# A mixture-of-experts loop: each pair's scatter placed between the gate and the up product, the first pair's left out, the last pair's activation and down product in halves

### What is the reference?

```python
def moe_ffn(h, router_w, router_b, w_gate, b_gate, w_up, b_up, w_down, b_down):
    ...                                   # top 4 of 32 logits, softmax over the 4
    def expert_block(args):
        xblk, e = args
        gt = jnp.minimum(xblk @ w_gate[e] + b_gate[e], SWIGLU_LIMIT)
        up = jnp.clip(xblk @ w_up[e] + b_up[e], -SWIGLU_LIMIT, SWIGLU_LIMIT)
        hid = (up + 1.0) * (gt * jax.nn.sigmoid(SWIGLU_ALPHA * gt))
        return hid @ w_down[e] + b_down[e]
    ...
    y = jax.ops.segment_sum(yb * slot_gate[:, None].astype(yb.dtype), slot_tok, num_segments=T + 1)[:T]
```

### What does the change do?

For all pairs but the first, the six scatter products and VectorE's additions move from between the up and the down product to between the gate and the up product. The first pair has none. In the last pair four of the six stand between gate and up, and two behind the up product; there VectorE works the activation out in two halves of 512 columns, and TensorE transposes the second half between the first and the second half of the down product. The shared banks are counted anew. The first turn is written out ahead of the loop.

```diff
+def aux_use(pair_half, k, first, final):
+    l = 13 * pair_half + k
+    if first:
+        return l - 6
+    return l - 3 if final and k >= 9 else l
...
@@ TensorE
                             for c in range(c0, c0 + CPM, 2):
+                                if final and bias == 2:
+                                    if c > c0:
+                                        pe.wait_ge(hid_act, pair + 2)
+                                        turn_hidden(1)
+                                    hidden_half_taken((c - c0) // 2)
...
                         product(0, 0, xgT, 0)
+                        pe.wait_ge(y_act, pair + 1)
+                        if not (first and half == 0):
+                            scatter_before(range(0, 4) if final else range(0, 6))
                         pe.wait_ge(up_act, pair + 1)
                         product(CPM, 2, xgT, 1)
-                        if not final:
+                        if final:
+                            scatter_before(range(4, 6))
+                            pe.wait_ge(hid_act, pair + 1)
+                            turn_hidden(0)
+                        else:
                             pe.wait_ge(pair_sel, pair + 2)
                             pe.wait_ge(low, NT)
-                            gather(0, aux)
-                        pe.wait_ge(y_act, pair + 1)
-                        pe.wait_ge(v_mark, VM["ybuf_zero"])
-                        for t, (t0, n) in enumerate(TILES):
-                            for hf in range(2):
-                                ps, sm_ = aux(2 + 2 * t + hf)
-                                mm(ps[0:n, :], SgT[1 - half][:, t, 0:n], ybuf[:, hf * 512:(hf + 1) * 512],
-                                   start=True, stop=True).then_inc(sm_, 1)
-                        pe.wait_ge(hid_act, pair + 1)
-                        turn(8, aux, ubuf)
-                        if final:
-                            for b, m in ((6, 11), (7, 10)):
-                                pe.wait_ge(drained[b], base[b] + i * 13 + m)
-                        else:
-                            ps, sm_ = aux(10)
+                            gather(6, aux)
+                            ps, sm_ = aux(8)
                             for t in range(NT):
                                 ins = tr(ps[:, t * P:(t + 1) * P], Sgat[:, t, :])
                             ins.then_inc(sm_, 1)
+                            pe.wait_ge(hid_act, pair + 1)
+                            turn(9, aux, ubuf)
                             turn(11, aux, xg)
                         product(2 * CPM, 4, hidT, 2)
...
-            turns(0, MID)
+            turn_body(0, first=True)
+            turns(1, MID)
...
@@ VectorE
+                        if not (first and half == 0):
+                            add_rows(range(0, 4) if final else range(0, 6))
+
                         dve.wait_ge(chunk_used, i * (2 * TURN) + 2 * (half * CPP + CPM))
...
                         dve.wait_ge(chunk_used, i * (2 * TURN) + 2 * (half * CPP + 2 * CPM))
+                        if final:
+                            dve.wait_ge(sig_act, pair + 1)
+                            for hf in range(2):
+                                cs = slice(hf * 512, (hf + 1) * 512)
+                                lstep(v.tensor_scalar(ubuf[:, cs], PS[:, 2 + hf, :], LIMIT, -LIMIT, ALU.min, ALU.max))
+                                lstep(v.scalar_tensor_tensor(out=ubuf[:, cs], in0=ubuf[:, cs], scalar=1.0, in1=gbuf[:, cs],
+                                                             op0=ALU.add, op1=ALU.mult))
+                                lmark(v.tensor_tensor(ubuf[:, cs], ubuf[:, cs], sbuf_[:, cs], ALU.mult), hid_act, pair + 1 + hf)
+                            add_rows(range(4, 6))
+                            break
...
-                        for t, (t0, n) in enumerate(TILES):
-                            for hf in range(2):
-                                k = 2 + 2 * t + hf
-                                xs = x3[0:n, t, hf * 512:(hf + 1) * 512]
-                                aux(k, v.tensor_tensor, xs, auxbank(k)[0:n, :], xs, ALU.add)
-                        if final:
-                            break
```

More of the change, by code:

```diff
@@ L343, in trunk_kernel @@
             + ["kS2", "kd", "os0", "rs0", "os2", "rs2", "os1", "rs1", "x20", "S2", "x22", "S0", "r0", "r2", "sel0", "m80", "x21a", "sse", "sel2", "m82",
-               "x21b", "ssel02", "r1", "sel1", "m81", "ssel1", "sgat", "ybuf_zero", "table"]
+               "x21b", "ssel02", "r1", "sel1", "m81", "ssel1", "sgat", "table"]
             + [f"moe{t}" for t in range(NT)] + [f"h3{t}" for t in range(NT)]
@@ L431, in trunk_kernel @@
         for b in (6, 7):
-            fills[b] += 13 * TURNS - (2 if b == 6 else 3)
+            fills[b] += 13 * TURNS - (2 if b == 6 else 3) - 3
         for t in range(NT):
@@ L492, in ov_chunk, with aux_base @@
             return w[:, r:r + 4 * P, :].rearrange("a (p k) f -> p (a k) f", p=P)
+        def aux_base(b, first):
+            return base[b] if first else base[b] - 3
         block = ctx.enter_context(nc.Block())
@@ L926, in _, with turn_body @@
             copy(SgT[0][:, :, :], bank("sgt")[:, 0:384].rearrange("p (t s) -> p t s", t=NT), "sgt")
-            def turn_body(i, last=False):
+            def turn_body(i, first=False, last=False):
                 for half in range(2):
@@ L937, in aux @@
                     def aux(k, out, width=512):
-                        l = 13 * half + k - (2 if final else 0)
+                        l = aux_use(half, k, first, final)
                         b, m = 6 + l % 2, l // 2
-                        act.wait_ge(filled[b], base[b] + 1 + m + i * 13)
-                        lstep(a.activation(out, PS[:, b, 0:width], ACT.Copy), drained[b], base[b] + 1 + m + i * 13)
+                        done = aux_base(b, first) + 1 + m + i * 13
+                        act.wait_ge(filled[b], done)
+                        lstep(a.activation(out, PS[:, b, 0:width], ACT.Copy), drained[b], done)
                     act.wait_ge(g_act, i * 2 + half + 2)
@@ L945, in turn_body @@
                     if not final:
[L946 to L949, removed]
-                    if not final:
-                        aux(10, SgT[1 - half].rearrange("p t s -> p (t s)"), 384)
+                        aux(6, xg[:, 0:512])
+                        aux(7, xg[:, 512:1024])
+                        aux(8, SgT[1 - half].rearrange("p t s -> p (t s)"), 384)
+                    aux(9, hidf[:, 0:512])
+                    aux(10, hidf[:, 512:1024])
                     act.wait_ge(chunk_used, i * (2 * TURN) + 2 * (half + 1) * CPP)
@@ L1452, in _, with turn_body @@
                 pe.nop().then_inc(s, 1)
-            def turn_body(i, n_ov=None, last=False):
+            def turn_body(i, n_ov=None, first=False, last=False):
                 if True:
@@ L1461, in aux, with scatter_before, hidden_half_taken, turn_hidden @@
                         def aux(k):
-                            l = 13 * half + k - (2 if final else 0)
+                            l = aux_use(half, k, first, final)
                             b, m = 6 + l % 2, l // 2
-                            pe.wait_ge(drained[b], base[b] + m + i * 13)
+                            pe.wait_ge(drained[b], aux_base(b, first) + m + i * 13)
                             return PS[:, b, :], filled[b]
+                        def scatter_before(ks):
+                            for k in ks:
+                                t, hf = k // 2, k % 2
+                                n = TILES[t][1]
+                                ps, sm_ = aux(k)
+                                mm(ps[0:n, :], SgT[1 - half][:, t, 0:n], ybuf[:, hf * 512:(hf + 1) * 512],
+                                   start=True, stop=True).then_inc(sm_, 1)
+                        def hidden_half_taken(hf):
+                            l = aux_use(half, 9 + hf, first, final)
+                            pe.wait_ge(drained[6 + l % 2], aux_base(6 + l % 2, first) + l // 2 + 1 + i * 13)
+                        def turn_hidden(hf):
+                            ps, sm_ = aux(9 + hf)
+                            for k in range(4):
+                                c1 = hf * RPP * P
+                                ins = tr(ps[:, k * P:(k + 1) * P], ubuf[:, c1 + k:c1 + RPP * P:RPP])
+                            ins.then_inc(sm_, 1)
                         def product(c0, b0, lhs, bias):
@@ L1494, in turn_body @@
                         pe.wait_ge(pair_sel, pair + 1)
-                        pe.wait_ge(drained[6], base[6] + i * 13 + 7 * half)
-                        pe.wait_ge(drained[7], base[7] + i * 13 + 6 * half)
+                        for b in (6, 7):
+                            pe.wait_ge(drained[b], aux_base(b, first) + i * 13 + half * ((4 if b == 6 else 3) if first
+                                                                                       else (7 if b == 6 else 6)))
```

(24 more changed lines are left out.)

### What does the profiler show before the change?

The page is one execution under the profiler, slowest core; times in us unless marked ns, Lnnn a source line. Parts: engine busy times, 40 slices in busy tenths (PEclk is TensorE's granted clock), DMA queues, the critical chain, the costliest instruction groups (busy, mean ns, idle before and its releaser), DMA issues.

```text
span 1261.3 us, 14555 instructions
## 1 busy us (share of the span) xinstructions
PE 1185.3 (94%) x5565; PEld 509.3 (40%) x5580; DVE 379.4 (30%) x727; ACT 197.3 (16%) x351; POOL 34.7 (3%) x112
## 2 busy tenths in 40 slices
PE   6999789999999999999999979999999999999896
PEld 4667685453333333333333323333333333332242
DVE  3751676475031221313030303031221313020233
ACT  2433421222001101100100000000100100000034
POOL 4003001000000000000000000000000000000000
PEclk9999899989999999999999989999999999999998
DMA  8931202758999999999999999999999999999901
GB/s 304 342 122 67 90 1 62 245 245 366 400 427 429 428 429 429 429 428 429 428 429 429 426 428 418 410 429 427 430 427 430 428 428 428 428 427 425 401 3 42
DMA packets 49315, 434.96 MB, mean 345 GB/s; under 512 B 6632, under 2 KB 13685, under 8 KB 23665
## 3 DMA queue, kind: packets, MB, share of 16 engines
q1 hardware_dynamic: 42873, 430.75, 82.1%
q10 hardware_dynamic: 6400, 3.66, 1.1%
HBM read 429.54 MB, written 4.11 MB: 344 GB/s over the span
## 4 chain that ended last, share of the span: by engine, by line
PE 75%; DMA 15%; DVE 4%; issue 2%; ACT 2%; ACTq 1%; SPq 0%; DVEq 0%; PEldq 0%
PE ps L1486 38%; DMA ring<-in_w_up 15%; PE ps L1121 7%; PE ps L1516 7%; PE ps L1397 5%; PE ps L1052 4%; PE ps L1200 3%; PE ps L1306 2%; PE ps L1290 2%; PE ps L1470 1%; PE ps L1421 1%; ACTq L856 1%; ACT q_region L941 1%; PE ps L1642 1%; PE ps L1633 1%
## 5 line engine op out<-in xcount | busy, mean ns | idle before, releaser
L1486 PE MATMUL ps<-ring,ht_region 128*64 128x512 f32 (+1 forms) x2176 | 452.5, 598 | 14.6 <-DMA ring<-in_w_up 14.6
L1486 PEld LDWEIGHTS ps<-ring,ht_region 128*64 128x64 f32 (+1 forms) x2176 | 147.0, 135 | 305.8 <-issue 305.8
L1486 PE MATMUL ps<-ring,q_region 128*64 128x512 f32 (+1 forms) x1088 | 223.2, 594 | 0.0
L2123 DVE TENSOR_SCALAR q_region<-ps 128x1024 f32<-128x1024 f32 x16 | 19.6, 1225 | 378.3 <-PE ps L1486 378.1
L1486 PEld LDWEIGHTS ps<-ring,q_region 128*64 128x64 f32 (+1 forms) x1088 | 71.7, 134 | 144.2 <-issue 144.2
L1516 PE MATMUL ps<-u_region,h_region 128*128 128x512 f32 (+1 forms) x192 | 93.6, 621 | 2.8 <-DVE x_resid L2110 2.8
L1121 PE MATMUL ps<-ht_region,ring 128*128 128x320 f32 x320 | 92.0, 447 | 0.9 <-PE ps L1121 0.9
L2131 DVE TENSOR_SCALAR q_region<-ps 128x1024 f32<-128x1024 f32 x16 | 19.6, 1225 | 206.8 <-PE ps L1486 206.7
L2110 DVE TENSOR_TENSOR x_resid<-ps,x_resid 128x512 f32<-128x512 f32 (+1 forms) x96 | 66.1, 688 | 39.0 <-PE ps L1516 37.1
L1121 PEld LDWEIGHTS ps<-ht_region,ring 128*128 128x128 f32 x320 | 61.9, 196 | 29.7 <-issue 6.8
L941 ACT ACTIVATE ht_region<-ps 128x512 f32<-128x512 f32 x30 | 17.9, 598 | 237.5 <-PE ps L1397 237.5
(11 more groups left out here) (426 smaller groups left out, 836.5 us busy)
## 6 DMA issues: line engine op xcount, KB each, us to landing
ring<-in_w_gate SPq DMA_DIRECT2D x64, 2048.0 KB, 26.2
ring<-in_w_up SPq DMA_DIRECT2D x64, 2048.0 KB, 17.5
ring<-in_w_down SPq DMA_DIRECT2D x56, 2048.0 KB, 21.6
ring<-in_w_down SPq DMA_DIRECT2D x16, 1024.0 KB, 14.2
ring<-in_w_in SPq DMA_DIRECT2D x5, 2048.0 KB, 18.2
ring<-in_w_out SPq DMA_DIRECT2D x2, 2048.0 KB, 12.1
ring<-in_w_ple_gate SPq DMA_DIRECT2D x1, 4096.0 KB, 24.6
x_resid<-in_x_prompt SPq DMA_DIRECT2D x4, 512.0 KB, 4.1
```

The source lines that it names most:

```text
L1486: ins = mm(PS[s0_:s0_ + width, b0 + hf, :], lhs[:, k, s0_:s0_ + width], w[a_][:, kk, hf * 512:(hf + 1) * 512], start=False, stop=(k == KT ...
```

### What were the times without the change?

| what | value |
|---|---|
| time, median of 3 runs | 1267.84 us |
| the profiled execution: time, span | 1262.98 us, 1261.3 us |
| TensorE (PE) busy | 1185.3 us (94%) |
| VectorE (DVE) busy, ScalarE (ACT) busy | 379.4 us (30%), 197.3 us (16%) |
| DMA: bytes read, rate from 380 to 480 us | 429.54 MB, 429 GB/s |
| three products of all pairs, L1486 | 675.7 us busy, 14.6 us idle before them, waiting for `w_up` |
| one addition to the residual, L2110, 128x512 | mean 688 ns |
| one product of a pair, L1486 | 13.95 us |
| chain that ended last, by engine | PE 75%, DMA 15%, DVE 4% |

### What did the forecast say?

The prediction took the weight transfers, at 429 GB/s, to bound the expert loop. Its terms, -5.9, -0.8 and -3 us, sum to -9.7 us, taken as 9: 1258.8 us, range 1253 to 1264.

### What happened to the run time?

Change in run time: -1.0%.

The changed kernel takes 1255.85 us, the median of 4 runs (1253.40 to 1257.17), beside 1269.09 us, also of 4 runs, for the kernel before: ratio 0.9896, 95% interval 0.9849 to 0.9942. Timed again later beside the kernel before, it took 1256.78 against 1266.62 us: 0.9930 (0.9903 to 0.9956). So the medians fell by 13.2 us the first time and by 9.8 us the second. The profiled execution took 1253.40 us, its span is 1251.7 us, 9.6 us under the 1261.3 us of before; the traces explain these 9.6 us.

The account below looks back on a forecast made before the run.

Parts of the forecast that it names:

- The first pair's scatter of zeros: First pair, ahead of the down product: without this scatter, slots come free and the weight stream moves 5.9 us earlier.
- A second, smaller stop of the transfers: Weight stream at 780 us: a hole of 0.06 of 20 us may shrink as TensorE's pause is split, -0.8 us.
- the two terms: Weight stream: -5.9 us from the first pair's scatter left out and -0.8 us from the hole at 780 us.
- moving a scatter inside the loop frees no time by itself: Expert loop: a moved scatter counts only where the weight transfers stall, and behind their end; elsewhere it gains nothing.
- The feared 1.5 us a pair: Every pair: shorter chain of bank uses and VectorE's earlier additions adding over 1.5 us would make TensorE the limit.
- The last pair's four scatter products: Last pair, between gate and up: hidden, as TensorE starts each pair up to 5 us earlier against the weights' arrivals.
- together -3 us: Behind the last up product: gap to the down product from 11.5 to about 7.2 us, +1.5 us inside that product.
- The rival, TensorE becoming the limit at 1275 us: Every pair: TensorE 1 us over the limit would give 1275 us; chance of slower by over 0.5%: 0.05.

### Why was the prediction right, and where it missed?

- **The measured outcome**, 0.990 to 0.993 of before, comes mainly from the expert weights arriving without a stop in the first pair: the scatter of zeros no longer stands ahead of the down product that frees the buffers. From the first gate product to the second half of the last up product it takes 5.3 to 6.7 us less than the 898.4 us of before. The transfers bound the loop, at 429 GB/s before and 428 GB/s after from 380 to 480 us. The Trainium skill, "DMA: Bandwidth & Descriptors", Specifications, gives 435 GB/s as the ceiling into SBUF; the trace's 428 to 429 GB/s lies just under it, and by that page's figure an estimate of what is left to the stream is 1 to 2%. The predicted fall was 9 us, to 1258.8 us; the profiled spans fell by 9.6 us (1261.3 to 1251.7), the medians by 13.2 us to 1255.85 us and, timed again, by 9.8 us. The part of the 13.2 us beyond the spans is explained by no trace.

- **The first pair's scatter of zeros, predicted at 5.9 us because its removal frees the slots of the weight ring earlier: right in mechanism, a little large in size.** The DMA engines' share from 310 to 320 us rose from 0.39 to 0.98. With that scatter left out alone the kernel was 0.9958 of before (4.9 us by the medians), and the stretch from the first gate product to the second half of the last up product was 5.2 us shorter.

- **A second, smaller stop of the transfers, 1.2 us near 780 us, was predicted to shrink by 0.8 us: right in direction, its size not resolved.** The DMA share there rose from 0.94 to 1.01 with the whole change and stayed at 0.94 with the first scatter left out alone, so it closes with the scatters moved. That it does so because TensorE's pause comes in two parts was argued and not tested. The stream ended 6.7 us earlier in the changed kernel's first profile, just the sum of the two terms, but 5.3 us earlier in its second, hardly more than the 5.2 us with the scatter left out alone; that the sum fits so well is luck.

- **What the prediction did not see is that leaving out the first scatter and moving the others need each other.** It priced the zero scatter by its own 5.94 us. With it put back at the new place, between the first pair's gate and up products, the kernel took 1.0081 of before. VectorE is still making the overflow table and splitting the gathered rows when the first gate product ends, TensorE waits 10.98 us for an addition that frees a bank, and the transfers stand still. Leaving that scatter out is worth about 18 us with the others moved and 5 us with the others in their old place. With every scatter moved and none left out the kernel took 1.0089 of before, no less.

- **That moving a scatter inside the loop frees no time by itself: right.** A pair's work on TensorE even grew a little, from 56.2 to 56.7 us (one down product to the next in the early pairs: 308.71 to 364.95, then 301.81 to 358.47). The waits for copies out of the two shared banks, 0.51 and 0.27 us ahead of transpositions where before there was one of 0.20 us, are the greater part of it. The 58.7 us of a pair's transfers hide it. The feared 1.5 us a pair did not come. The last pair's four scatter products ahead of its up product were hidden as predicted: the second half of that product still waited 1.17 us for its weights.

- **The term that missed is the last, "together -3 us" behind the last up product: it was 1.8 us.** The prediction made it of a gap of 7.2 us to the down product where there were 11.5 us, and a pause of 1.5 us inside that product, which gives 2.8 us. Both parts came out (7.2 us, 1164.13 to 1171.32, and 1.4 us between the halves); left out was the clock. TensorE stood for 3.47 us, and then ran part of the time at the lower of its two levels, 1.2 instead of 2.4 GHz (granted clock 0.70 from 1168 to 1172 us, 0.87 in the next 4 us): the first half of the down product took 7.90 us instead of 7.07 us. The gap's 7.2 us is in part luck, as it holds slow work too: from the first transposition to the down product it took 1.86 us, and 1.46 us at full clock with VectorE's last two additions placed ahead of its second half. The Trainium skill, "TensorE: Matmul & The Clock Gate", What's actually happening, puts it so: "the default state is throttled, and activity releases the throttle"; the trace agrees, as the lower clock stands right behind a wait and goes as TensorE works on, and with the wait cut to 1.30 us the clock stayed at 1.00 and the half product at 7.07 us.

- **Cutting the last pair's activation and down product in halves brings nothing as built.** With the last pair in one piece the kernel was 0.9935 of before, with halves 0.9930, and the stretch from the first gate to the last down product 921.5 against 922.3 us. From the last up product's end to the down product's end it took 25.4 us before, 22.1 us in one piece with the scatter moved, and 23.6 us in halves: what is gained there comes of the move, and the halves give 1.5 us of it back. The first half's transposition gets a PSUM bank that an addition frees only behind VectorE's second half. With the two additions ahead of the second half, the same stretch fell to 20.2 us.

- **The rival, TensorE becoming the limit at 1275 us, did not happen**; but a slower end of about that time was near by another way, the kernel with every scatter moved and the first one kept (1272.54 us).

### What carries over to other kernels?

Where transfers bound a loop, look in the first trip for the moment at which they stop for want of a free buffer: work ahead of the first release is paid nearly in full (5.2 of 5.9 us here), while the same work in a later trip costs nothing as long as the transfers take longer than the trip's work (58.7 against 56.7 us here). Before a task moves to an earlier place, ask what the engine that must drain it (take its results out of PSUM) is doing there in the first and the last trip: a scatter of 5.9 us cost 18 us where VectorE was not ready for it. When an activation is cut in halves, see to it that the first half's consumer shares no bank with work queued behind the second half.

### What did the runs show of the hardware that was not expected?

- The granted clock fell after short waits, and not always after waits of equal length. Behind waits of 3.47 and 3.96 us TensorE was slow each time; with the first scatter left out alone, half a product behind a wait of 2.65 us for weights took 8.77 us instead of 7.07; with the two additions between VectorE's halves it took 8.77 us behind 2.31 us; with every scatter moved, 8.77 us behind 2.71 us; while behind 2.60 us in the changed kernel it took 7.07 us. Four scatter products took 5.49 us behind a wait of 2.76 us in one kernel, with a granted clock of 0.60 from 1170 to 1174 us, and 3.91 us behind 2.77 us in the kernel before. What tells these cases apart stays open.
- With the first pair's scatter kept at the new place, a stop of TensorE of 10.98 us early in the loop idled the DMA engines for 15.7 of the 30 us from 280 to 310 us (shares 0.83, 0.00 and 0.60) and for another 1.2 us from 320 to 340 us, and the stretch up to the last up product grew by 18.0 us: neither the ring's 8 slots nor the rest of the loop took any of it up.
- The first gate product started between 263.2 and 271.5 us in eight profiles, though nothing ahead of it was changed but two operations of VectorE that clear memory. That is as large as the effect studied here, and the reason to count stretches from that point.
